# GpSimd's subtraction for the low part of a weight tile, written as four operations over two chunks each

**Profile.** One profiled execution on the slowest core, in us unless ns is written; L12 is line 12 of the kernel. 1 busy time (PEld: TensorE's weight loads), 2 busy tenths in 40 slices (PEclk: granted clock), 3 DMA queues, 4 the chain that ended last, 5 costly groups with the idle time before them and its releaser, 6 DMA issues.

```text
span 3546.4 us, 61171 instructions
## 1 busy us (share of the span) xinstructions
PE 3417.1 (96%) x19318; PEld 3142.4 (89%) x19318; DVE 3012.6 (85%) x5973; ACT 1575.2 (44%) x2335; POOL 1401.6 (40%) x1140
## 2 busy tenths in 40 slices
PE   6999999999999999999999999999999999999999
PEld 5767778999999999999977777789999999999999
DVE  6799877998888788888868997789988897888888
ACT  3474434444555433333345734434455554333333
POOL 0000003575666555446500000137666664544543
PEclk9999999999999999999999999999999999999999
DMA  5112272468999999999921123635699999999998
GB/s 196 66 60 72 89 257 99 144 196 272 370 375 354 329 340 347 348 344 327 335 79 60 60 79 110 230 107 166 193 321 362 353 356 324 356 354 332 345 347 286
DMA packets 408601, 863.51 MB, mean 243 GB/s; under 512 B 165520, under 2 KB 231056, under 8 KB 407952
## 3 DMA queue, kind: packets, MB, share of 16 engines
q1 hardware_dynamic: 297456, 539.62, 45.3%
q0 software_dynamic: 73728, 268.47, 21.1%
q10 hardware_dynamic: 37152, 52.45, 4.0%
HBM read 774.41 MB, written 85.98 MB: 243 GB/s over the span
## 4 chain that ended last, share of the span: by engine, by line
issue 50%; PE 26%; POOL 18%; DMA 3%; DVE 2%; POOLq 0%; ACT 0%; SPq 0%; DVEq 0%; ACTq 0%
POOL w_lo L523 7%; PE ps L847 7%; PE ps L849 7%; PE ps L848 7%; POOL gbuf L539 6%; POOL spare L553 5%; DMA raw<-stream 2%; PE ps L589 1%; PE ps L591 1%; PE ps L590 1%; DMA gbuf<-u_rows,ids_u 0%; DMA gelu_scratch<-g_out 0%; DVE w_lo L1799 0%; POOLq L552 0%; DMA cg<-gelu_scratch 0%
## 5 line engine op out<-in xcount | busy, mean ns | idle before, releaser
L911 ACT CAST w_hi<-raw 128x1024 fp32r<-128x1024 f32 x680 | 715.8, 1055 | 886.8 <-DMA raw<-stream 850.4
L589 PE MATMUL ps<-h_hi,w_hi 128*128 128x384 f32 (+1 forms) x2944 | 1064.6, 362 | 15.4 <-DVE w_lo L1724 12.7
L591 PE MATMUL ps<-h_hi,w_lo 128*128 128x384 f32 (+1 forms) x2944 | 1036.7, 352 | 0.0
L590 PE MATMUL ps<-h_lo,w_hi 128*128 128x384 f32 (+1 forms) x2944 | 1035.9, 352 | 0.0
L847 PE MATMUL ps<-cf_hi,w_hi 128*128 128x384 f32 x2048 | 692.5, 338 | 13.3 <-DVE w_lo L1799 8.5
L848 PE MATMUL ps<-cf_lo,w_hi 128*128 128x384 f32 x2048 | 690.1, 337 | 0.0
L849 PE MATMUL ps<-cf_hi,w_lo 128*128 128x384 f32 x2048 | 689.9, 337 | 0.0
L553 POOL TENSOR_TENSOR spare<-spare 128x1 f32<-128x1 f32 x504 | 359.2, 713 | 777.7 <-DVE y_sp L1778 478.0
L589 PEld LDWEIGHTS ps<-h_hi,w_hi 128*128 128x128 f32 x2944 | 554.6, 188 | 72.2 <-DVE w_lo L1724 17.3
L590 PEld LDWEIGHTS ps<-h_lo,w_hi 128*128 128x128 f32 x2944 | 555.2, 189 | 38.6 <-issue 5.7
L591 PEld LDWEIGHTS ps<-h_hi,w_lo 128*128 128x128 f32 x2944 | 554.2, 188 | 37.3
(11 more groups left out here) (254 smaller groups left out, 4540.6 us busy)
## 6 DMA issues: line engine op xcount, KB each, us to landing
raw<-stream SPq DMA_DIRECT2D x682, 512.0 KB, 5.2
gelu_scratch<-g_out ACTq DMA_DIRECT2D x256, 192.0 KB, 5.8
cg<-gelu_scratch SPq DMA_DIRECT2D x256, 192.0 KB, 6.0
c_scratch<-stage SPq DMA_DIRECT2D x64, 512.0 KB
cg<-c_scratch SPq DMA_DIRECT2D x256, 128.0 KB, 5.1
qT<-ada SPq DMA_DIRECT2D x32, 512.0 KB, 6.1
cgate<-ada SPq DMA_DIRECT2D x32, 512.0 KB, 5.4
w_rows<-ada SPq DMA_DIRECT2D x32, 512.0 KB, 7.4
```

Source lines behind the costliest of these rows:

```text
L589: nc.tensor.matmul(ps[:, b, 0:n], wh, hi[:, c, t0:T], start=c == 0, stop=False)
L590: nc.tensor.matmul(ps[:, b, 0:n], wh, lo[:, c, t0:T], start=False, stop=False)
L591: mm = nc.tensor.matmul(ps[:, b, 0:n], wl, hi[:, c, t0:T], start=False, stop=c == C - 1)
L911: nc.scalar.copy(w_hi[:, s], raw[:, s]).then_inc(hi_done, 1)
```

**Timings so far.**

| what | before |
|---|---|
| median time | 3550.75 us (3 runs, 3548.97 to 3553.28) |
| profiled execution: time, span | 3548.25 us, 3546.4 us |
| TensorE busy (matmuls) | 3417.1 us, 96% |
| VectorE busy | 3012.6 us, 85% |
| ScalarE busy | 1575.2 us, 44% |
| GpSimd busy | 1401.6 us, 40%, 1140 instructions |
| the subtraction at L523 | 317.1 us, 112 times, 2839 ns each |
| granted TensorE clock | 0.99 of full speed |

**Task.**

```python
def peer(h, w_query, sub_keys, u_tab, v_tab):
    q = (xt @ w_query).reshape(T, N_RET_HEADS, 2, HALF_KEY)
    s = jnp.einsum('thpd,hpnd->thpn', q, sub_keys)
    s_half, i_half = lax.top_k(s, TOPK_HALF)
    ...
    top_s, pos = lax.top_k(cand_s, TOPK)
    ids = jnp.take_along_axis(cand_i, pos, axis=-1)
    gates = jax.nn.softmax(top_s, axis=-1)
    a = gelu(jnp.einsum('chkd,cd->chk', u_tab[ids], xt))
    return jnp.einsum('chk,chkd->cd', gates * a, v_tab[ids])
```

**Patch.** The subtraction over the 8 chunks of a tile is written as four over 2 chunks each. The same number of elements is subtracted, the instructions at this place go from 1 to 4 for each tile, and only the last of the four counts up `lo_done`.

```diff
                     high = pool.snap(g + 1)
                     pool.wait_ge(hi_done, high)
-                    nc.gpsimd.tensor_tensor(w_lo[:, s], raw[:, s], w_hi[:, s].bitcast(F32),
-                                            ALU.subtract).then_inc(lo_done, 1)
+                    for c in range(0, C, 2):
+                        part = nc.gpsimd.tensor_tensor(w_lo[:, s, c:c + 2], raw[:, s, c:c + 2],
+                                                       w_hi[:, s, c:c + 2].bitcast(F32), ALU.subtract)
+                    part.then_inc(lo_done, 1)
```

**Forecast.** The prediction took TensorE to set the pace, VectorE close behind, with GpSimd's subtraction off the path by a wide margin. It summed 3550.75 us plus 0 to 2 us of added waits to 3551.5 us, range 3547 to 3560.

**Effect.** Run time went up by 0.78%.

| what | before | after |
|---|---|---|
| median time | 3549.86 us (4 runs, 3546.8 to 3553.28) | 3580.07 us (4 runs, 3572.88 to 3589.4) |
| ratio | | 1.0078, 95% interval 1.006 to 1.0095 |
| profiled execution: time, span | 3548.25 us, 3546.4 us | 3589.4 us, 3587.6 us |
| TensorE / VectorE busy | 3417.1 / 3012.6 us | 3431.7 / 2966.8 us |
| GpSimd busy | 1401.6 us | 1450.5 us |

The medians lie 30.2 us apart (0.85%); the ratio, 1.0078, is not the quotient of the two medians and makes it some 28 us. The execution profiled after is the slowest of its four, so its span is 41.2 us longer than the one before. Some 12 us of that arise behind both routing stages, about the 11 us by which this pair of executions lies further apart than the medians.

A forecast was written before the change was run, and what follows sets the result against it.

The forecast's parts named there:

- no change: Whole kernel: time within 0.2% of before, given 77%; faster by over 0.2% got 6%, slower 17%.
- That TensorE sets the pace and VectorE stands close behind: Where GpSimd makes low parts: TensorE busy 39.96 to 40 of every 40 us, VectorE 35.0 to 39.2.
- The fixed cost of three more operations: GpSimd's subtraction: about 0.20 us per operation, so about 0.6 us more a tile, 67 us of GpSimd's time over 112 tiles.
- the price of a tile beside VectorE's large operations: Routing: a GpSimd tile goes from about 3.6 to about 4.2 us, just what TensorE takes; lead shrinks 2 to 4 us.
- the 1 us a layer that was put down: Both layers: 1 us of added waits in each, part hidden since TensorE waits for VectorE at the routing's end anyway.
- The way to the slower side: About 35 contended tiles in two layers: short operations cost more or wait anew, 0.5 us each, 17 us, 3568 us; slower 17%.
- the sum: Whole kernel: 3550.75 us plus 0 to 2 us of added waits, say 3551.5 us.

**Why the prediction was wrong.**

The prediction was 3551.5 us, 3547 to 3560, with 77% on no change; measured were 3580.07 us. The main cause: GpSimd's subtraction and VectorE's large two-input operations wait for each other a whole instruction at a time, and four short operations pay for a turn each where one paid once. GpSimd then gives a tile in 6.1 us beside them, TensorE wants one in 4.16 us, and TensorE is what sets the time.

- **That TensorE sets the pace and VectorE stands close behind: right.** VectorE gained much (its 16 operations at the `ALU.mult` line went from a median of 4373 to 2712 ns, and its last large reduction in the first layer ended 17.6 us sooner) and the kernel only got slower. The full 40 us that TensorE was said to be busy hold for the stretches cited; at both ends of the stage, from 520 to 560 and from 800 to 840 us, it was busy 35.64 and 37.33.
- **The fixed cost of three more operations, put at 0.6 us a tile: 0.41 us** (2.82 against 2.41). It was rightly held to be harmless where GpSimd idles 3.96 us before the next tile. With VectorE's large operations left out, splitting all tiles cost 2.7 us, inside the scatter.
- **The step that failed: the price of a tile beside VectorE's large operations.** The prediction took the 3.6 us that it measures there before and added the 0.6, 4.2 us, "just what a tile takes on TensorE". But 3.6 is the mean of six unlike tiles: before, three of them took 4.45 us, one 3.54 and two 2.4. The 1.2 us above the undisturbed 2.4 were not a slowdown of the work, which splitting leaves alone; they were waits of up to 2.05 us each for one turn, and such a wait falls on every instruction that meets a large operation. The rows of before had this sign: 2.4, 3.5 and 4.46 us for the same operation, the longest being 2.4 plus nearly all of a 2.29 us VectorE operation, and the VectorE operation at 4.37 us beside it. Measured after, in the first layer: the tiles that met these operations took 4.9 to 7.1 us each, for the 4.2 of the prediction, and TensorE waited for the low parts 24.2 us in the whole kernel, for the 1 us a layer that was put down.
- **The way to the slower side was named, with 17%, and sized too small**: "every one of them waits anew for VectorE's long ones", 0.5 us for each of 35 tiles, 17 us. With only 20 tiles of each layer split, those beside the large operations, the kernel took 3580.18 us against 3553.94, 26 us for 40 tiles or 0.65 us each; with the other 36 split it took 3561.47 us, 7.5 us for 72 tiles, with waits of TensorE where the large operations had moved onto split tiles.
- **Not in the sum: the clock.** Behind some of TensorE's waits the granted clock fell to its lower level: from 688 to 690 us, just after a wait of 2.26 us, it stood at 0.56. The stretches of after from 686 to 700 us and from 720 to 734 us, each with such a wait, stand at 0.88 (stretch, length, busy us and instructions of TensorE's matmuls and weight loads, VectorE, ScalarE and GpSimd; then granted clock, DMA share, GB/s):

```profile
660.00:686.00 26.00, 25.27 (x146) 24.95 (x144) 25.41 (x85) 12.53 (x16) 21.52 (x22) 1.00 0.56 167
686.00:700.00 14.00, 12.47 (x63) 12.47 (x64) 13.66 (x59) 4.13 (x5) 10.53 (x15) 0.88 0.45 119
700.00:720.00 20.00, 18.63 (x107) 18.15 (x105) 19.54 (x40) 9.45 (x12) 17.41 (x15) 1.00 0.58 171
720.00:734.00 14.00, 12.97 (x65) 12.97 (x66) 13.57 (x70) 4.13 (x5) 11.87 (x16) 0.88 0.42 128
```

A mean of 0.88 over 14 us, part of it at 1.2 GHz instead of 2.4, is 1.7 us of TensorE's work lost, behind a wait of 2.3 to 2.4 us each. It did not follow every time: behind the longest wait of this stage, 2.62 us before 750.5 us, the clock stood at 1.00, and of the seven waits over 2 us in both layers five were followed by the lower clock. What decides it is open. In the first layer the waits of TensorE's matmuls, 10.2 us, and twice 1.7 us for the clock make 13.6 us.

That agrees with the delay in the traces: GpSimd's last tile ends at 804.8 us before and 818.0 after in the first layer (13.2 us late), and in the second at 2556.7 and 2586.1 (29.4 us late). Rows of after that these ends are read from:

```profile
815.21 2.81 POOL L524 TENSOR_TENSOR w_lo<-raw,w_hi 128x256 fp32r<-128x256 f32 x4 [1.35 <-ACT w_hi L913]
...
2397.30 2.82 POOL L524 TENSOR_TENSOR w_lo<-raw,w_hi 128x256 fp32r<-128x256 f32 x4 [3.54 <-ACT w_hi L913]
...
2583.25 2.81 POOL L524 TENSOR_TENSOR w_lo<-raw,w_hi 128x256 fp32r<-128x256 f32 x4 [1.35 <-ACT w_hi L913]
```

At 2397.30 us, the first expert tile of the second layer, the delay was 15.6 us (2381.67 before). So the two routing stages lose 13.2 and 13.8 us, 27 us in a pair of executions that lies 41.2 us apart, where the medians lie 30.2 apart. How the 30.2 us divide over the stages in a median execution is not shown.

The Trainium skill, in "SBUF — State Buffer", section "Who interferes with whom", says that a VectorE instruction with two SBUF inputs contends with a GpSimd instruction that reads SBUF, that whichever issues first has the shared ports for its whole instruction while the other fully blocks, and that a reduction never takes part on trn2. The traces agree on all three: a piece of 0.72 us lasts 2.77 us beside the two-input operations, the VectorE operation 4.37 us beside a whole subtraction, and beside the reduction, which stays at 2.29 us, the pieces take 0.7 us.

**What to carry to other kernels.**

Where two engines exclude each other instruction by instruction, the length of an instruction is its share of the time: cutting one engine's work into short pieces hands the time to the other, here from 4.5 to 6.1 us a tile, for an engine that had no use for it. Before splitting an operation, look at the spread of its durations, not at the mean: a minimum of 2.38 and a maximum of 4.46 us on equal shapes is a wait inside the operation, and the number of operations multiplies it. Keep operations long on the engine whose results the pacing engine waits for; two pieces cost 4 us here (not clear of zero), four cost 30.

**What was not expected of the hardware.**

Waits for the other engine show up as busy time. A subtraction of 256 elements took 0.72 us alone and up to 2.86 us beside a VectorE operation of 2.29 us, all of it counted as GpSimd busy. The subtraction's line grew by 65.7 us (317.1 to 382.8), of which 112 x 0.41 = 46 us are the fixed cost and the other 20 us waiting. VectorE's busy time fell by 45.8 us (3012.6 to 2966.8) with the same 5973 instructions: that was waiting too, and it had been hidden in a VectorE that looked busy at 39.2 of 40 us.
